# Reordering the first three loads of an eight-core decoder step

## The chip, the cores and the metric

The kernel runs on the 8 cores of one Trainium2 chip. Every core runs the same program on its own share of the tokens and reads its own copy of all weights. The time is device microseconds (us) of the slowest core, the median of the runs shown.

## What is computed

One step of a two-layer decoder trunk, for a prompt of 512 tokens and 8 sample streams of 4 tokens, in float32. Layer 0 mixes tokens by sliding-window attention, layer 1 by a short gated convolution; both layers have a cross-attention into 256 memory tokens beside it and a squared-ReLU MLP after it.

```python
for i in range(DEPTH):                       # DEPTH = 2
    h = _rms_norm(x, p["norm_mix"][i])
    z = h @ (w_in_att if i == 0 else w_in_conv)      # 1024 -> 1536 or 2560
    o_self = attention(q, k, v) if i == 0 else gb * causal_conv(gc * u)
    o_x = _cross_attend(qx, mem_k[i], mem_v[i])
    x = x + concatenate([o_self, o_x]) @ w_out[i]    # 1024 -> 1024
    hm = _rms_norm(x, norm_mlp[i])
    x = x + square(relu(hm @ w_up[i])) @ w_down[i]   # 1024 -> 4096 -> 1024
```

## The kernel before

A core has 70 rows of activations (64 prompt tokens, 4 sample tokens, 2 halo rows). So few rows make the weights the work: each core streams 92 units of weights, 128 x 2048 float32 (1 MB) each, in the order in which they are used, through 12 buffers `w_stage`. To keep float32 accuracy with the faster matrix format, each unit is split in two: ScalarE (ACT) writes the rounded part `w_hi` (a copy, which the profile puts under line 759), VectorE (DVE) the remainder `w_lo` (line 1091), and TensorE (PE) does three products per 128 rows of the unit (lines 369 to 371): hi by hi, lo by hi, hi by lo. The activations are transposed on PE, multiplied by the norm's gains on DVE (`xT_g`), and split the same way into `xT_hi` (ACT) and `xT_lo` (DVE). `w_hi` has four buffers; a `w_stage` buffer is loaded anew when PE has used the unit (`w_used`).

Each engine has its instructions in a fixed order, written out by hand, and waits on semaphores. Transfers are issued by SyncE (SP) in one list (lines 294 to 336): x (`xm`, 70 x 1024, 280 KB), unit 0 in two halves of its columns (a row of 4 KB out of every row of 8 KB; `w_first` is signalled by the first half), `xhalo` (512 KB), units 1 and 2, a part of `con_b`, unit 3, the memory tokens and so on. ScalarE issues one transfer at the start (line 856): `con_a` (128 rows of 712 bytes: norm gains and the identity for the transposes). It is a queue of its own beside SP's.

The opening goes like this. PE multiplies zeros (`run_still`, lines 424 and 425), waits for x and con_a (lines 429 and 430), transposes x in two parts (line 354), multiplies zeros 12 times more, and then waits for the split of unit 0. ACT does `x_hi` twice (lines 857 and 858), then in its order the four quarters of unit 0 (lines 859 to 862), the squares of x and of the halo, `halo_hi`, unit 1 in two halves (lines 869 to 878), two roots, unit 2 (line 882), the reading of the first panel "kv" when PE has finished it (lines 884 to 886), and unit 3 (line 887). Everything in that list before an item must be done before it starts. DVE follows with the remainders.

Of the kernel before, what the change touches and what calls it, by code (L numbers as in the profile page):

```python
# [24 lines left out]
T = OWN + ST + HALO  # L25
# [14 lines left out]
UNIT = KU * NW  # L40
# [46 lines left out]
def build_kernel(nc, xm, xh, mem, wst, ca, cb, kcT, vc, xkT, xv, o_y, o_kv, o_kc, o_vc, o_m, o_cv):  # L87
# [4 lines left out]
    def place(name, shape, dt=f32, at=None):  # L92
        size = (int(np.prod(shape[1:])) * 4 + 31) // 32 * 32
        where = top[0] if at is None else at
        if at is None:
            top[0] += size
            assert top[0] <= nc.sbuf_usable_end, (name, top[0], nc.sbuf_usable_end)
        return nc.alloc_sbuf_tensor_at(name, shape, dt, offset=where), where


    w_stage, w_lo = [], []
# [5 lines left out]
    x, _ = place("x", [128, D])  # L107
# [75 lines left out]
    with ExitStack() as ctx:  # L183
        def sem(name):
            return ctx.enter_context(nc.semaphore(name))
# [5 lines left out]
        ld = {n: sem("ld_" + n) for n in ("x", "ca", "xh", "mem", "cb", "cb_rest", "masks", "kc", "vc", "xk", "xv")}  # L191
        w_in = [sem(f"w_in{i}") for i in range(NSTG)]
        w_his, w_los, w_used = (sem(n) for n in ("w_his", "w_los", "w_used"))
        w_first, w_first_hi, w_first_lo, w_half_hi, w_half_lo, still_set = (sem(n) for n in ("w_first", "w_first_hi", "w_first_lo", "w_half_hi", "w_half_lo", "still_set"))
# [91 lines left out]
        @block.sync  # L286
        def _(sp):
            def weights(n):

                if n >= NSTG:  # L290
                    sp.wait_ge(w_used, n - NSTG + 1)
                sp.dma_start(w_stage[n % NSTG][:, :], wst[n]).then_inc(w_in[n % NSTG], 16)

            sp.dma_start(x[0:T, :], xm).then_inc(ld["x"], 16)
            for j in range(2):
                w = slice(j * 2 * NW, (j + 1) * 2 * NW)
                sp.dma_start(w_stage[0][:, w], wst[0, :, w]).then_inc(w_in[0] if j else w_first, 16)
            sp.dma_start(xhalo[:, :], xh).then_inc(ld["xh"], 16)
            weights(1)
            weights(2)  # L300
            sp.dma_start(con_b[:, 0:B_FIRST], cb[:, 0:B_FIRST]).then_inc(ld["cb"], 16)
            weights(3)
            sp.dma_start(memx[:, :, :], mem).then_inc(ld["mem"], 16)
            weights(4)
            weights(5)
            sp.dma_start(con_b[:, B_FIRST:B_MSELF], cb[:, B_FIRST:B_MSELF]).then_inc(ld["cb_rest"], 16)
            for n in range(6, 8):
                weights(n)
            sp.wait_ge(tp_full, TP.index(("xh", 1)) + 1)
            sp.dma_start(kT[:, :, H + T:KEYS], kcT).then_inc(ld["kc"], 16)  # L310
            sp.dma_start(vcs[:, :], vc).then_inc(ld["vc"], 16)
            sp.dma_start(con_b[0:T, B_MSELF:B_N], cb[0:T, B_MSELF:B_N]).then_inc(ld["masks"], 16)
            weights(8)
            def cached_keys(l):
                sp.dma_start(mkT[:, :, NMEM:XKEYS], xkT[:, l]).then_inc(ld["xk"], 16)

            cached_keys(0)
            for n in range(9, NSTG):
                weights(n)

            sp.wait_ge(n_ssq, R_MEM + 2)
            sp.wait_ge(tp_full, TP.index(("mem", 3)) + 1)
            sp.dma_start(xvs[:, :, :, :], xv).then_inc(ld["xv"], 16)
            for n in range(NSTG, U_MEM[1] + 1 + NSTG):
                weights(n)

            sp.wait_ge(tp_full, TP.index(("sx0", 1)) + 1)
            cached_keys(1)
            for n in range(U_MEM[1] + 1 + NSTG, NU):
                weights(n)  # L330
            for i, (a, b) in enumerate(Y_PARTS):

                sp.wait_ge(x_add, 7 + i)
                sp.dma_start(o_y[:, a:b], x[0:T1, a:b]).then_inc(out_y, 16)
            sp.wait_ge(out_y, 16 * len(Y_PARTS))
            sp.wait_ge(out_a, 16 * 4)
# [420 lines left out]
        def _(act):  # L757
            def copy(out, in_, **kw):
                return act.activation(out, in_, ACT.Copy, **kw)  # L759
# [22 lines left out]
            def x_hi(key, h, rows=T):  # L782
                norm_hi((key, h), xT_hi[:, 4 * h:4 * h + 4, 0:rows], xT_g[:, 4 * h:4 * h + 4, 0:rows])
# [62 lines left out]
            def probs_out(kv):  # L846
# [6 lines left out]
                copy(pT[:, kv % 2, 0, :], bank[:, 0:GRP * T])  # L853
                copy(pT[0:T, kv % 2, 1, :], bank[0:T, GRP * T:2 * GRP * T]).then_inc(pt_s, 1)

            act.dma_start(con_a[:, :], ca).then_inc(ld["ca"], 16)
            x_hi("x", 0)
            x_hi("x", 1)
            for j in range(KU):
                w = slice(j * NW, (j + 1) * NW)  # L860
# [793 lines left out]
```

## Time and profile before

| | |
|---|---|
| median of 3 runs | 328.6 us (328.58 to 343.51) |
| the profiled execution, its own time | 328.69 us |
| its span, slowest core (core 1) | 326.9 us |
| spans of the 8 cores | 325.3 to 326.9 us |
| busy share: PE, DVE, ACT | 96%, 81%, 77% |
| moved by DMA | 101.22 MB, mean 310 GB/s |

The span runs from the first to the last instruction of a core; the profiled execution's own time holds 1.8 us more than the slowest core's span. In the 40 slices of the page each slice is 8.2 us long. TensorE's busy digit is 8 or 9 in all of them but the second and the last (7 and 5). The DMA digit is 7 in the first slice and 9 until the weights run out near the end; the GB/s of the first three slices are 178, 317 and 333.

### The profile page before, as it was taken

Reading aid. Unit: us, or ns where it says so; the run is one execution under the profiler, and the core shown is the slowest. Engines: PE = TensorE matmul, PEld = TensorE weight load, DVE = VectorE, ACT = ScalarE, POOL = GpSimd, SP = SyncE. Lnnn points to the kernel's source line nnn. Section 1 sums busy time; section 2 is a strip of 40 time slices with the busy share of each in tenths; the row PEclk is TensorE's granted clock in tenths of the full one; section 3 lists DMA queues with packets and bytes.
Section 4 is the critical chain, followed back from the end, with each engine's and each line's share of the span. In section 5 each row is a group of like instructions: output and inputs, shape, how many; then the busy total and the mean of one; then the engine's idle time right before and its main releaser. Section 6 shows DMA issues by size and latency. Waiting matters only on the chain.

```text
span 326.9 us, 4190 instructions; the slowest of 8 cores (325.3 to 326.9 us)
## 1 busy us (share of the span) xinstructions
PE 313.9 (96%) x1590; PEld 197.6 (60%) x1590; DVE 264.3 (81%) x271; ACT 251.4 (77%) x306; POOL 24.3 (7%) x39
## 2 busy tenths in 40 slices
PE   8798999999999999999999999899999999999995
PEld 3465687777656666666666555565566656656662
DVE  2569998886797879877978987899988987797782
ACT  2798889896788866966887698988878696679660
POOL 0030104411045000000000000000000000000000
PEclk9999999999999999999999999999999999999999
DMA  7999999999999999999999999999999999999101
GB/s 178 317 333 340 331 301 330 328 344 324 333 351 347 332 322 345 346 330 354 339 348 341 345 346 342 327 328 335 338 342 354 336 348 346 344 328 327 53 2 34
DMA packets 15891, 101.22 MB, mean 310 GB/s; under 512 B 1820, under 2 KB 3306, under 8 KB 4096
## 3 DMA queue, kind: packets, MB, share of 16 engines
q1 hardware_dynamic: 15456, 100.33, 91.4%
q0 software_dynamic: 272, 0.54, 0.4%
q8 instruction: 13, 0.21, 0.2%
q10 hardware_dynamic: 144, 0.09, 0.1%
q14 instruction: 6, 0.05, 0.0%
HBM read 100.14 MB, written 0.82 MB: 309 GB/s over the span
## 4 chain that ended last, share of the span: by engine, by line
PE 70%; DVE 14%; ACT 6%; DMA 6%; issue 2%; SPq 1%; DVEq 0%; ACTq 0%
PE acc L369 13%; PE acc L370 12%; PE acc L371 12%; PE dn L369 9%; PE dn L370 9%; PE dn L371 9%; DMA w_stage<-wst 6%; DVE w_lo L1091 5%; ACT w_hi L759 4%; DVE w_lo L1106 3%; PE tp L670 1%; PE tp L570 1%; DVE w_lo L1169 1%; ACT p_x L826 1%; DVE xT_lo L1117 1%
## 5 line engine op out<-in xcount | busy, mean ns | idle before, releaser
L1091 DVE TENSOR_TENSOR w_lo<-w_stage,w_hi 128x2048 fp32r<-128x2048 f32 x77 | 173.5, 2292 | 25.7 <-ACT w_hi L759 25.7
L759 ACT ACTIVATE w_hi<-w_stage 128x2048 fp32r<-128x2048 f32 (+2 forms) x94 | 165.7, 1799 | 7.5 <-PE acc L371 4.4
L369 PE MATMUL acc<-w_hi,xT_hi 128*70 128x512 f32 (+1 forms) x192 | 77.1, 401 | 5.0 <-DVE w_lo L1169 1.6
L370 PE MATMUL acc<-w_hi,xT_lo 128*70 128x512 f32 (+1 forms) x192 | 75.5, 393 | 0.0
L371 PE MATMUL acc<-w_lo,xT_hi 128*70 128x512 f32 (+1 forms) x192 | 75.5, 393 | 0.0
L369 PE MATMUL dn<-w_hi,uT_hi 128*70 128x512 f32 (+1 forms) x128 | 50.6, 396 | 0.0
L370 PE MATMUL dn<-w_hi,uT_lo 128*70 128x512 f32 (+1 forms) x128 | 50.4, 393 | 0.0
L371 PE MATMUL dn<-w_lo,uT_hi 128*70 128x512 f32 (+1 forms) x128 | 50.3, 393 | 0.0
L369 PEld LDWEIGHTS acc<-w_hi,xT_hi 128*70 128x70 f32 (+1 forms) x192 | 26.7, 139 | 24.1 <-issue 5.9
L371 PEld LDWEIGHTS acc<-w_lo,xT_hi 128*70 128x70 f32 (+1 forms) x192 | 26.7, 139 | 17.8
L370 PEld LDWEIGHTS acc<-w_hi,xT_lo 128*70 128x70 f32 (+1 forms) x192 | 26.7, 139 | 14.6
L759 ACT ACTIVATE uT_hi<-tp 128x280 fp32r<-128x280 f32 (+1 forms) x16 | 6.5, 404 | 34.4 <-PE tp L670 34.4
L371 PEld LDWEIGHTS dn<-w_lo,uT_hi 128*70 128x70 f32 (+1 forms) x128 | 17.8, 139 | 12.0
L370 PEld LDWEIGHTS dn<-w_hi,uT_lo 128*70 128x70 f32 (+1 forms) x128 | 17.8, 139 | 11.5
L369 PEld LDWEIGHTS dn<-w_hi,uT_hi 128*70 128x70 f32 (+1 forms) x128 | 17.7, 139 | 11.6
L1106 DVE TENSOR_TENSOR w_lo<-w_stage,w_hi 128x1024 fp32r<-128x1024 f32 x14 | 16.9, 1215 | 1.2 <-ACT w_hi L759 1.2
L369 PE MATMUL acc<-w_hi,mT_hi 128*128 128x512 f32 x32 | 13.6, 425 | 0.0
L369 PE MATMUL acc<-w_hi,oT_hi 128*70 128x512 f32 (+1 forms) x32 | 12.8, 399 | 0.4 <-DVE oT_lo L1289 0.4
L371 PE MATMUL acc<-w_lo,oT_hi 128*70 128x512 f32 (+1 forms) x32 | 12.6, 393 | 0.0
L370 PE MATMUL acc<-w_hi,oT_lo 128*70 128x512 f32 (+1 forms) x32 | 12.6, 393 | 0.0
L371 PE MATMUL acc<-w_lo,mT_hi 128*128 128x512 f32 x32 | 12.6, 392 | 0.0
L370 PE MATMUL acc<-w_hi,mT_lo 128*128 128x512 f32 x32 | 12.6, 392 | 0.0
(161 smaller groups left out, 333.6 us busy)
## 6 DMA issues: line engine op xcount, KB each, us to landing
w_stage<-wst SPq DMA_DIRECT2D x91, 1024.0 KB, 16.4
w_stage<-wst SPq DMA_DIRECT2D x2, 512.0 KB, 7.4
memx<-mem SPq DMA_DIRECT2D x1, 1024.0 KB, 19.9
xhalo<-xh SPq DMA_DIRECT2D x1, 512.0 KB, 9.7
mkT<-xkT SPq DMA_DIRECT2D x2, 256.0 KB, 19.8
xvs<-xv SPq DMA_DIRECT2D x1, 512.0 KB, 10.6
x<-xm SPq DMA_DIRECT2D x1, 280.0 KB
con_b<-cb SPq DMA_DIRECT2D x1, 192.0 KB, 14.5
```

The source lines that it names most:

```text
L369: pe.matmul(out, a_hi, w_hi[sh][:, w], start=(first and j == 0), stop=False)
L370: pe.matmul(out, a_lo, w_hi[sh][:, w], start=False, stop=False)
L371: mm = pe.matmul(out, a_hi, w_lo[sl][:, w], start=False, stop=(last and j == KU - 1))
L570: mm = pe.matmul(banks[p][0:T, a:b], qT[r, int(part > 0), c, :], kT[r, kv // 2, k:k + b - a], start=(part == 0), stop=(part == 2))
L670: mm = pe.transpose(bank[:, c * rows:(c + 1) * rows], u_act[0:rows, g % 2, c * 128:(c + 1) * 128], ident[0:rows, 0:rows])
L759: return act.activation(out, in_, ACT.Copy, **kw)
L826: return act.activation(dst, src, ACT.Exp, bias=smx[0:T, 0, stat:stat + 1], scale=-1.0, accum_out=smx[0:T, 1, stat:stat + 1])
L1091: ins = dve.tensor_tensor(w_lo[n % NSTG][:, :], w_stage[n % NSTG][:, :], w_hi[n % NHI][:, :].bitcast(f32), ALU.subtract)
L1106: ins = dve.tensor_tensor(w_lo[n % NSTG][:, w], w_stage[n % NSTG][:, w], w_hi[n % NHI][:, w].bitcast(f32), ALU.subtract)
L1117: dve.tensor_tensor(dst, src, hi.bitcast(f32), ALU.subtract).then_inc(n_lo, 1)
L1169: dve.tensor_tensor(w_lo[n][:, w], w_stage[n][:, w], w_hi[n % NHI][:, w].bitcast(f32), ALU.subtract).then_inc(w_los if j else w_half_lo, 1)
```

## The change

Unit 0 is stored in memory as its left half, whole, and then its right half, whole: each half is 512 KB without gaps, 128 rows of 4 KB. The two loads of it read these halves into the same places as before, and they now stand first in SyncE's list. x is issued by ScalarE, in front of con_a, on the queue that carried con_a alone. Nothing else is moved; the rows of both loads are still 4 KB long, and unit 0 is loaded nowhere else.

```diff
@@ SyncE @@
-            sp.dma_start(x[0:T, :], xm).then_inc(ld["x"], 16)
+            halves = wst[0:1].rearrange("o p w -> (o p w)").rearrange("(j p w) -> j p w", j=2, w=UNIT // 2)
             for j in range(2):
                 w = slice(j * 2 * NW, (j + 1) * 2 * NW)
-                sp.dma_start(w_stage[0][:, w], wst[0, :, w]).then_inc(w_in[0] if j else w_first, 16)
+                sp.dma_start(w_stage[0][:, w], halves[j]).then_inc(w_in[0] if j else w_first, 16)
             sp.dma_start(xhalo[:, :], xh).then_inc(ld["xh"], 16)
             weights(1)
@@ ScalarE @@
+            act.dma_start(x[0:T, :], xm).then_inc(ld["x"], 16)
             act.dma_start(con_a[:, :], ca).then_inc(ld["ca"], 16)
             x_hi("x", 0)
             x_hi("x", 1)
@@ host @@
+    wu[0] = np.concatenate([wu[0][:, 0:UNIT // 2].reshape(-1), wu[0][:, UNIT // 2:].reshape(-1)]).reshape(128, UNIT)
     wst = np.stack(wu)
```

## Rows read from the trace of the kernel before

**Rows 1.** Span and mean granted clock of single cores (three of eight).
```profile
core 1: 326.9 us, clock 0.999
core 3: 326.1 us, clock 0.998
core 6: 325.3 us, clock 0.999
```

**Rows 2.** Core 1, what SyncE waited for: us in total, times, longest.
```profile
SPq L292 <- PE acc L371: 151.9, 49, 12.3
```

**Rows 3.** Core 1, chain that ended last, in order of time: start us, us.
```profile
0.74 0.44 SPq L294
...
4.62 18.13 DMA w_stage<-wst
```

**Rows 4.** Core 1, ScalarE's timeline: start us, us, what, [idle before, releaser].
```profile
0.75 0.40 ACTq L856 DMA_DIRECT2D con_a<-ca  x1
...
6.25 0.80 ACT L759 ACTIVATE xT_hi<-xT_g 128x280 fp32r<-128x280 f32 x2 [3.79 <-DVE xT_g L1113]
8.29 2.38 ACT L759 ACTIVATE w_hi<-w_stage 128x512 fp32r<-128x512 f32 x4 [1.24 <-DMA w_stage<-wst]
...
14.99 2.02 ACT L759 ACTIVATE w_hi<-w_stage 128x1024 fp32r<-128x1024 f32 x2 [1.03 <-DMA w_stage<-wst]
...
21.38 0.67 ACT L759 ACTIVATE z<-acc,rstd 70x512 f32<-70x512 f32 x1
22.77 1.91 ACT L759 ACTIVATE w_hi<-w_stage 128x2048 fp32r<-128x2048 f32 x1 [0.72 <-DMA w_stage<-wst]
```

**Rows 5.** Core 6, ScalarE's timeline.
```profile
7.65 2.42 ACT L759 ACTIVATE w_hi<-w_stage 128x512 fp32r<-128x512 f32 x4 [1.43 <-DMA w_stage<-wst]
...
19.92 0.47 ACT L811 ACTIVATE s<-acc,rstd 70x256 f32<-70x256 f32 x1 [0.17 <-PE acc L371]
...
20.87 1.91 ACT L759 ACTIVATE w_hi<-w_stage 128x2048 fp32r<-128x2048 f32 x1
```

**Rows 6.** Core 3, ScalarE's timeline.
```profile
6.50 0.79 ACT L759 ACTIVATE xT_hi<-xT_g 128x280 fp32r<-128x280 f32 x2 [4.03 <-DVE xT_g L1113]
...
21.98 1.92 ACT L759 ACTIVATE w_hi<-w_stage 128x2048 fp32r<-128x2048 f32 x1 [0.65 <-DMA w_stage<-wst]
```

**Rows 7.** Core 1, TensorE's timeline, 0 to 10 us.
```profile
1.20 3.59 PE L425 MATMUL dn<-still 128*128 128x512 bf16 x8 [1.20 <-DVE still L1148]
4.99 0.92 PE L354 MATMUL tp<-con_a,x 70*128 70x70 f32 x8 [0.19 <-DMA con_a<-ca]
5.74 2.76 PE L425 MATMUL dn<-still 128*128 128x512 bf16 x12
9.79 0.42 PE L369 MATMUL acc<-w_hi,xT_hi 128*70 128x512 f32 x1 [1.30 <-DVE w_lo L1158]
```

**Rows 8.** Core 1, DMA queues in 0 to 4 us (packets, MB) and issues (KB, us to landing).
```profile
q1 hardware_dynamic: 107, 0.38, 40.7%
q10 hardware_dynamic: 134, 0.09, 8.3%
...
w_stage<-wst SPq DMA_DIRECT2D x2, 512.0 KB, 7.4
...
x<-xm SPq DMA_DIRECT2D x1, 280.0 KB
...
con_a<-ca ACTq DMA_DIRECT2D x1, 89.0 KB, 4.1
```

**Rows 9.** Core 2, busy time by stretch; last columns: PE clock, DMA share, GB/s.
```profile
4.00:6.00 2.00, 2.00 (x12) 1.31 (x11) 0.63 (x2) 0.14 (x1) 0.00 (x0) 1.00 1.09 133
...
8.00:10.00 2.00, 0.75 (x4) 0.27 (x3) 1.02 (x2) 1.52 (x3) 0.00 (x0) 1.00 1.05 412
```

**Rows 10.** Core 3, the same stretches.
```profile
4.00:6.00 2.00, 0.99 (x11) 0.57 (x10) 0.00 (x0) 0.00 (x0) 0.00 (x0) 1.00 1.03 289
...
8.00:10.00 2.00, 2.00 (x10) 0.89 (x8) 1.46 (x3) 1.32 (x3) 0.00 (x0) 1.00 1.03 299
```

## The prediction

> **What bounds the kernel now.** I read the spans by core first, then what SyncE waits for, then the chain that ended last, then the timelines of ScalarE and TensorE over the opening on several cores, and last the DMA views.
>
> In the body the transfers don't set the time: SyncE, which has to find a free buffer before each load, waited 151.9 us in 49 places for PE alone [rows 2], so weights lie ready and PE is the bound. Whatever the change does, it does in the first 23 us, and it counts only as far as it moves what the body hangs on.
>
> The chain of core 1 [rows 3] names that: from SyncE's first issue at 0.74 it runs into one wait of 18.13 us that begins at 4.62, the transfer of unit 3. ACT's split of unit 3 starts at 22.77, after 0.72 us of idle time that this transfer ended [rows 4]. From there on all cores need the same time. Span less start of that split: core 1 326.9 - 22.77 = 304.1, core 3 326.1 - 21.98 = 304.1, core 6 325.3 - 20.87 = 304.4 [rows 1, 4 to 6]. So the span is 304.25 (+- 0.15) plus the start of ACT's split of unit 3, and the question is only when the slowest core gets there.
>
> Three things can hold that start, and ACT's fixed order brings them together:
> - Unit 3's landing: it held cores 1 and 3 (idle time before the split ended by the DMA) [rows 4, 6].
> - Unit 1's split, plus what follows it on ACT up to the end of the reading of panel "kv": 21.38 + 0.67 - 14.99 = 7.06 us on core 1 [rows 4]. It would have let core 1 start at 22.05.
> - The chain of computation from the first split of unit 0. On core 6 ACT had to wait for PE's panel (0.17 us) and started unit 3 at once behind the reading, 20.87 - 7.65 = 13.2 us behind the first split of unit 0 [rows 5].
>
> So core 1, whose first split began at 8.29, could at best have reached 8.29 + 13.2 = 21.5. Where does 8.29 come from? The first half of unit 0 took 7.4 us from issue to landing, as the median of both halves [rows 8]; ACT had idled 1.24 us for it, because `x_hi` was over at 6.25 + 0.80 = 7.05 [rows 4]. So x had 1.24 us in hand on core 1, and the weights were late. I call the end of `x_hi` E. On core 3, E is 7.29 [rows 6].
>
> **The change, part by part.**
>
> *SyncE loses one issue.* x's issue takes 0.44 us of SyncE [rows 3]; every later issue on that queue (both halves, the halo, units 1 to 3, con_b, memory) comes that much earlier. While the queue has a backlog this is worth nothing; at most it is worth 0.44 us. I take 0 and keep 0.44 as the bound.
>
> *ACT gains one issue.* It costs ACT some 0.4 us (con_a's took 0.40) in a time when ACT had nothing to do: its idle time before `x_hi` was 3.79 us [rows 4]. It is hidden, but con_a's own issue moves from 0.75 to about 1.2, behind x.
>
> *Unit 0's first half goes ahead of x.* This is the aim of the edit, and here is its price. In the first 4 us core 1's queues moved 107 packets of SP's queue and 134 of ACT's [rows 8], side by side: 0.8 of a row of SP for one row of ACT. The two queues take turns at the same DMA engines. So x, now on ACT's queue, shares each turn with unit 0: its 70 rows of 4 KB let about 70 rows of unit 0 past. Then con_a's 128 rows follow on the same queue, and let past 0.8 x 128 = 102 rows at the measured ratio, 128 at most. In all 172 to 198 rows of 4 KB, 0.70 to 0.81 MB, where before only 0.38 - 0.29 = 0.09 MB of weights had moved by 4 us [rows 8]. So 0.61 to 0.72 MB more pass before con_a is in, and PE's transposes of x need both (at 4.99 its wait ended with con_a) [rows 7].
>
> The time for that depends on the rate. Cores 2 and 3 together read 133 + 289 = 422 GB/s in 4 to 6 us, while unit 0 was loaded, and 412 + 299 = 711 in 8 to 10, when mostly whole rows without gaps were read [rows 9, 10]. I read the early dip as the price of unit 0's gaps (half of each 8 KB), which the new layout takes away: some 310 to 355 GB/s for a core. Then x and con_a are 0.61 / 0.355 = 1.7 to 0.72 / 0.31 = 2.3 us later; I take 2.1. Lower bound: con_a's small rows go by threes between the weights' rows, so that about 110 rows, 0.36 MB net of the 0.09, pass: 1.0 us at 355 GB/s, 1.2 with part of con_a's later issue. Upper bound: the dip stays, and 0.66 MB go at 422 / 2 = 211 GB/s: 3.1 us.
>
> *What this does to E.* E moves by the same 2.1: core 1 to 9.15, core 3 to 9.39. The first half of unit 0 will be there before that, since it no longer queues behind x. So the wait changes hands: ACT waits for x and con_a instead of for unit 0, and unit 0 lies ready. Behind it on ACT is everything else of the opening, and DVE and PE behind ACT. PE's twelve multiplications of zeros move along with x (2.76 us from 5.74 on, over 1.29 us before the first product) and stay covered [rows 7].
>
> *What it does to units 1 to 3.* The bytes ahead of them are the same. They gain what the dip cost: 1.05 MB of unit 0 for each of two cores, about half of it at 422 GB/s rather than 711, is 1.05 / 0.422 - 1.05 / 0.711 = 1.0 us. Core 1's unit 3 would land near 21.8, and unit 1 near 14.0.
>
> *The sum.* Split of unit 3 at the latest of: E + 13.2 = 9.39 + 13.2 = 22.6 on core 3; unit 1's way, 14.0 + 7.06 = 21.1; unit 3's landing, 21.8. The first decides. Span 304.25 + 22.6 = 326.85 against 326.9 before. The profiled execution's own time was 328.69, 1.8 above its span, and the median 328.6, the same within 0.1. So: 326.85 + 1.8 = 328.6 us. About 1 us won on the transfers is given back by x; the cores come closer together, but the slowest stays where it was.
>
> *A rule beside it.* The rows show that the queues of SP and ACT alternate [rows 8]. The Trainium skill, in "DMA: Bandwidth & Descriptors", section "Issuing engines are not separate DMA queues", says the same in principle and adds that issuing from several engines saves only the sequencer's time to issue. By that alone the estimate would be x's issue time, and it speaks against a second path for x.
>
> **The rivals.**
>
> *x comes early enough, and the weights' gain stays.* For it: core 1's x had 1.24 us in hand, and the lower bound of its delay is 1.2. Against it: con_a now stands behind x on one queue. E on core 3 is then 7.29 + 1.2 = 8.5, its split 21.7, unit 3 lands at 21.8: span 326.0, 327.8 us.
>
> *Slower: the dip isn't due to the layout.* Then unit 0 crawls as before, but x and con_a crawl with it. Delay 3.1, E on core 3 10.39, split 23.6, span 327.85, 329.6 us. It decides from a delay of 22.77 - 13.2 - 7.29 = 2.3 us on; below that core 3 stays ahead of core 1's old start. For it: the dip may belong to any first read. Against it: while core 2 sped up to 412 its neighbour still had 299, and the pair only then reached 711 [rows 9, 10].
>
> *Only the issue time counts.* Nothing waits for x that matters, the bytes are the same, the dip stays, and unit 3 lands 0.44 earlier: 326.9 - 0.44 + 1.8 = 328.3 us. It is the skill's rule by itself; x's small reserve speaks against it.
>
> *TensorE's clock falls.* Between the first zeros and the transposes PE idled 0.2 us on core 1 (1.20 + 3.59 = 4.79 to 4.99) [rows 7]; with x 2.1 later it idles 2.3. The first eight multiplications of zeros took 0.45 us each, the later twelve 0.23 [rows 7]: half pace and full pace, as of 1.2 and 2.4 GHz (the granted clock is written as 1.00 in the stretches that I read [rows 9, 10]). If the pace falls in the gap, the twelve take 5.4 instead of 2.76 us and the first product comes up to 2.6 us later: 331 us. Against it: the longest gap that I see, 1.29 us, cost nothing.
>
> **How the numbers follow.** x takes over the bound, no visible change: 45%, 328.6 us, its own range 328.1 to 329.1. x early enough: 26%, 327.8. The dip stays: 20%, 329.6. Issue time alone: 4%, 328.3. The clock: 5%, 331. The range reaches from the early case, less 0.3 for the spread of the cores, to the dip's case plus 0.4: 327.5 to 330.0. About 2% (6.6 us) is what a measurement of this kernel can tell from no change, and no case comes near it: faster 1%, same 98%, slower 1%.
>
> **What would show it.** On ACT: `x_hi` ends near 9.2 to 9.4 and unit 0's split follows at once, with no wait for the DMA. On PE: the transposes start near 7.1, released by con_a. GB/s in 4 to 6 us: near 310 or more for a core if the layout was the cause, near 210 if not. Unit 3's split: 13.2 behind the first, with no wait for the DMA. I am wrong if ACT still idles for unit 0 (x was early), if unit 3's split again waits for its transfer, or if the span less its start is no longer 304.25.

## The result, and the profile after

| | before | changed |
|---|---|---|
| median of the runs | 328.62 us | 334.9 us (334.7 to 335.28) |
| ratio to before | 1 | 1.019, 95% interval 1.0174 to 1.0206 |
| span of the slowest core, profiled execution | 326.9 us (core 1) | 333.2 us (core 6) |
| spans of the 8 cores | 325.3 to 326.9 us | 331.2 to 333.2 us |

The change costs 6.3 us. 334.9 us lies outside the predicted range of 327.5 to 330.0, and the interval reaches across the 2% that no case of the prediction was to come near. Some executions, such as the one of the kernel before with 343.51 us, ran in a slower state of the chip, and the ratios here and below leave them out. All eight cores are later. Span and granted clock of three of them, changed kernel (as in [rows 1]):

```profile
core 1: 331.9 us, clock 1.000
core 5: 331.2 us, clock 0.990
core 6: 333.2 us, clock 1.000
```

The chain that ended last, core 6, in order of time (start, us, what; in [rows 3] its long piece was unit 3's transfer):

```profile
0.75 0.66 ACTq L856
...
1.44 9.46 DMA con_a<-ca
...
11.03 1.17 PE tp L354 x8
12.20 5.11 PE dn L425 x12
...
28.97 1.81 ACT w_hi L759
```

The piece of 18.13 us for unit 3 is gone. In its place stands `con_a`, a transfer of 89 KB that takes 9.46 us; right behind it stand the twelve multiplications of zeros, which take 5.11 us of the chain. ScalarE's timeline of the same core shows what this does to the two splits on which the prediction was built (start, us, what, idle time before and its releaser; the rows of before are [rows 4, 5]):

```profile
0.75 0.66 ACTq L856 DMA_DIRECT2D x<-xm  x1
1.44 0.37 ACTq L857 DMA_DIRECT2D con_a<-ca  x1
...
12.33 0.83 ACT L759 ACTIVATE xT_hi<-xT_g 128x280 fp32r<-128x280 f32 x2 [9.20 <-DVE xT_g L1114]
13.06 2.17 ACT L759 ACTIVATE w_hi<-w_stage 128x512 fp32r<-128x512 f32 x4
...
27.92 0.47 ACT L811 ACTIVATE s<-acc,rstd 70x256 f32<-70x256 f32 x1 [0.63 <-PE acc L371]
28.29 0.68 ACT L759 ACTIVATE z<-acc,rstd 70x512 f32<-70x512 f32 x1
28.86 1.91 ACT L759 ACTIVATE w_hi<-w_stage 128x2048 fp32r<-128x2048 f32 x1
```

ACT now idles 9.20 us before `x_hi` (3.79 on core 1 before). The split of unit 0 follows at once at 13.06 with no wait for a transfer: the weights lie ready. The split of unit 3 starts at 28.86, again with no wait for a transfer; before, the latest core started it at 22.77 [rows 4]. That is 6.1 us, nearly the whole loss: 333.2 - 326.9 = 6.3.

TensorE, core 6 (compare [rows 7]: the transposes began at 4.99, and twelve multiplications of zeros took 2.76 us):

```profile
1.20 3.59 PE L425 MATMUL dn<-still 128*128 128x512 bf16 x8 [1.20 <-DVE still L1149]
11.03 1.17 PE L354 MATMUL tp<-con_a,x 70*128 70x70 f32 x8 [6.24 <-DMA con_a<-ca]
11.99 5.32 PE L425 MATMUL dn<-still 128*128 128x512 bf16 x12
16.76 0.79 PE L369 MATMUL acc<-w_hi,xT_hi 128*70 128x512 f32 x1
```

TensorE stands still for 6.24 us, released by `con_a`, and then multiplies at half its pace: 0.44 us for a multiplication of zeros instead of 0.23. So the 6.1 us are two losses. The split of unit 0 at 13.06 plus the 13.2 us of [rows 5] would have brought the split of unit 3 to 26.26, 3.5 us later than 22.77. The other 2.6 us (28.86 - 26.26) are the same work on a slow TensorE: 15.8 us from split to split instead of 13.2 (14.8 to 15.8 on the eight cores).

DMA, core 6, from 0 to 11 us: queues (packets, MB, share) and issues (KB, median us from issue to landing); the rows of before are [rows 8], over 4 us.

```profile
q1 hardware_dynamic: 475, 1.95, 65.3%
q10 hardware_dynamic: 228, 0.38, 13.9%
...
w_stage<-wst SPq DMA_DIRECT2D x2, 512.0 KB, 7.0
...
con_a<-ca ACTq DMA_DIRECT2D x1, 89.0 KB, 9.5
```

By about the time `con_a` was in (10.9 us), SyncE's queue had moved 1.95 MB. The prediction let 0.70 to 0.81 MB pass. On the eight cores `con_a` took 8.4 to 9.5 us from its issue, against 3.5 to 4.6 before.

The same queues, first up to the end of x's packets, then from there to `con_a`'s landing:

```profile
q1 hardware_dynamic: 166, 0.63, 46.0%
q10 hardware_dynamic: 84, 0.29, 18.1%
...
q1 hardware_dynamic: 307, 1.29, 89.7%
q10 hardware_dynamic: 144, 0.09, 8.8%
```

ACT's queue (q10) carried x's 0.29 MB in the first stretch and `con_a`'s 0.09 MB in the second, and both times SyncE's queue (q1) moved far more beside it than turn for turn. On the eight cores x was in at 5.8 to 6.4 us, against 4.1 to 5.1 before, and `con_a` followed 3.6 to 4.6 us behind it, against 0.2 before.

### The profile page after: what moved, and what is told of

It is laid out like the page before. It is cut to its first block, busy times and chain, and to the rows that moved or that the text cites. A ratio compares the mean times of both kernels' runs of the same rounds, so it can differ in the third digit from the quotient of the medians.

```text
span 333.2 us, 4190 instructions; the slowest of 8 cores (331.2 to 333.2 us)
## 1 busy us (share of the span) xinstructions
PE 316.3 (95%) x1590; PEld 198.8 (60%) x1590; DVE 264.3 (79%) x271; ACT 250.8 (75%) x306; POOL 24.0 (7%) x39
## 4 chain that ended last, share of the span: by engine, by line
PE 73%; DVE 14%; ACT 7%; DMA 3%; issue 2%; ACTq 0%; DVEq 0%
PE acc L369 13%; PE acc L371 13%; PE acc L370 13%; PE dn L369 9%; PE dn L370 9%; PE dn L371 9%; DVE w_lo L1092 5%; ACT w_hi L759 4%; DMA con_a<-ca 3%; DVE w_lo L1107 3%; PE dn L425 2%; PE tp L670 1%; PE tp L570 1%; DVE w_lo L1170 1%; PE tp L354 1%
## 5 line engine op out<-in xcount | busy, mean ns | idle before, releaser
L759 ACT ACTIVATE xT_hi<-xT_g 128x280 fp32r<-128x280 f32 (+1 forms) x8 | 3.4, 436 | 14.1 <-DVE xT_g L1114 13.9
L1114 DVE TENSOR_TENSOR xT_g<-tp,con_a 128x280 f32<-128x280 f32 (+1 forms) x8 | 3.5, 443 | 11.5 <-PE tp L354 11.5
```

Source lines behind the costliest of these rows:

```text
L1114: dve.tensor_tensor(dst, src, gain4(norm, h, rows), ALU.mult).then_inc(n_g, 1)
```

## The experiments

The theory to test, A: `con_a` is late because of the new order of issues, as bulk loads are now in front of it. Inside A three places were possible: unit 0 issued ahead of it, the loads that SyncE issues after unit 0, or `con_a`'s place behind x on one queue (the first expectation below has only this last one as its A). The rival B: it is the new layout of unit 0 that hurts. Beside both stands the clock: whether the second loss comes from TensorE's slow pace after its idle time. The diffs below are against the changed kernel unless said otherwise.

**1. The layout alone.** x goes back to the head of SyncE's list, and ACT issues `con_a` alone; the halves of unit 0 stay contiguous.

```diff
@@ SyncE @@
+            sp.dma_start(x[0:T, :], xm).then_inc(ld["x"], 16)
             for j in range(2):
@@ ScalarE @@
-            act.dma_start(x[0:T, :], xm).then_inc(ld["x"], 16)
             act.dma_start(con_a[:, :], ca).then_inc(ld["ca"], 16)
```

> Unit 0 in two contiguous halves, x again first on SyncE's queue, con_a alone on ScalarE's. Theory A (the loss comes from con_a standing behind x on ScalarE's queue, the layout is harmless and takes the dip of 4 to 6 us away): no loss; unit 3 lands some 0.5 to 1.0 us earlier on the slowest core, first split of unit 0 at 7 to 8 us; 327.6 to 328.2 us, and the GB/s of 4 to 6 us rise from 133 to 289 a core to some 290 or more. Theory B (the layout itself costs time, for example because all cores now read one dense region at once): the loss stays here, 331 us or more. Theory C (layout without effect): 328.6 us, dip as before.

Measured: 328.59 us, ratio 0.9992 (0.9981 to 1.0002). B falls: the layout costs nothing. The gain that A expected beside it, to 327.6 to 328.2 us, is missing too: by the total time the layout has no effect, as C said, though in the profiled execution seven of the eight spans fell to 325.1 to 325.6 us. What the eighth shows is in two timelines of TensorE, core 5 first, then core 6:

```profile
5.90 2.75 PE L426 MATMUL dn<-still 128*128 128x512 bf16 x12
...
5.97 5.03 PE L426 MATMUL dn<-still 128*128 128x512 bf16 x12
```

```profile
core 5: 325.1 us, clock 1.000
core 6: 326.8 us, clock 1.000
```

Core 6 ran at the slow pace here, although `con_a` was in by 5 us, and its 326.8 us set the time. Its split of unit 3 began at 22.50; on the other seven cores it began between 20.9 and 21.2 us (20.87 to 22.77 in [rows 4 to 6]).

The layout also was to cure the dip in the transfers of cores 2 and 3 between 4 and 6 us. Windows of core 2, then of core 3 (the last column is GB/s), with the layout alone:

```profile
4.00:6.00 2.00, 2.00 (x12) 1.13 (x11) 0.40 (x2) 0.00 (x0) 0.00 (x0) 1.00 0.91 182
...
4.00:6.00 2.00, 1.77 (x12) 0.89 (x11) 0.20 (x1) 0.00 (x0) 0.00 (x0) 1.00 1.02 221
```

and in the changed kernel:

```profile
4.00:6.00 2.00, 0.79 (x2) 0.00 (x0) 0.00 (x0) 0.00 (x0) 0.00 (x0) 1.00 1.00 293
...
4.00:6.00 2.00, 0.79 (x2) 0.00 (x0) 0.00 (x0) 0.00 (x0) 0.00 (x0) 1.00 1.14 286
```

182 + 221 = 403 GB/s with the new layout and the old order, hardly different from the 422 of before; 579 with both. These two cores mislead, though. In the same window all eight cores together (the sum of each one's line) moved 1589 GB/s before, 1833 with the layout alone and 2140 with both: the layout does take a part of the dip away, if far less than the 290 or more for a core that A expected (1833 / 8 = 229).

**2. The order alone.** Unit 0 lies in memory as before and is read with gaps; the order of issues is the changed one.

```diff
-                sp.dma_start(w_stage[0][:, w], halves[j]).then_inc(w_in[0] if j else w_first, 16)
+                sp.dma_start(w_stage[0][:, w], wst[0, :, w]).then_inc(w_in[0] if j else w_first, 16)
```

> Unit 0 strided as before, x on ScalarE's queue ahead of con_a as in the change. Theory A: the whole loss is here, and somewhat more since unit 0's dip returns under x and con_a: con_a in at 10 to 12 us, 334.5 to 336.5 us. Theory B: no loss, 328 to 329 us.

Measured: 335.68 us, ratio 1.0207 (1.0192 to 1.0221). The order alone makes the whole loss, as A expected. TensorE (its first three transposes) and the DMA issues on core 6:

```profile
11.74 0.58 PE L353 MATMUL tp<-con_a,x 70*128 70x70 f32 x3 [6.95 <-DMA con_a<-ca]
```

```profile
con_a<-ca ACTq DMA_DIRECT2D x1, 89.0 KB, 10.2
```

Here cores 2 and 3 read 213 + 287 = 500 GB/s in 4 to 6 us, gaps and all, and all eight 2071 (1589 before, 2140 with both changes). So the greater part of the dip's cure is the order, as far as one execution of each tells.

**3. `con_a` ahead of x on ACT's queue.** The two issues of ACT change places.

```diff
-            act.dma_start(x[0:T, :], xm).then_inc(ld["x"], 16)
             act.dma_start(con_a[:, :], ca).then_inc(ld["ca"], 16)
+            act.dma_start(x[0:T, :], xm).then_inc(ld["x"], 16)
```

> As the changed kernel, but ScalarE issues con_a ahead of x. Theory A1 (only the taking of turns counts): con_a is in by 5, x's 70 rows share with unit 0 and land at 6 to 6.5 us, first split of unit 0 at 8 to 8.7; 328.0 to 328.6 us. Theory A2 (the second transfer on ScalarE's queue starts late whatever it is, because SyncE's big transfers are served in between): x's first rows start 1.5 us or more behind con_a's last and x lands at 8 or later, split of unit 0 at 10 or later, TensorE half as fast after the gap: 330 us or more.

Measured: 333.4 us, 1.0138 (1.0116 to 1.0159). TensorE now waits for x instead; cores 0 and 3:

```profile
7.51 1.20 PE L354 MATMUL tp<-con_a,x 70*128 70x70 f32 x8 [3.02 <-DMA x<-xm]
...
8.43 1.20 PE L354 MATMUL tp<-con_a,x 70*128 70x70 f32 x8 [3.64 <-DMA x<-xm]
```

`con_a` was in at 5.1 to 7.9 us, and the transposes, which now wait for x, began at 7.5 to 10.4. The one that is issued second comes late, and even `con_a`, issued at the same moment as unit 0 (0.74) and with nothing in front of it on its own queue, is 0.4 to 2.9 us later than before, core by core. A1 (328.0 to 328.6 us) falls. A2 has the time right, 330 us or more, but not its sign: x's first rows began at 4.0 to 4.8 us, before `con_a`'s last had moved, and not 1.5 us behind them. The order of the pair decides 1.5 us (334.9 - 333.4), not the loss.

**4. TensorE kept busy until `con_a` is in.** 30 multiplications of zeros instead of 8 at the head.

```diff
-            run_still(8)
+            run_still(30)
```

> As the changed kernel, but TensorE multiplies zeros 30 times instead of 8 before it waits for x and con_a, which fills most of its idle gap (4.8 to about 9.5 us). If the slow pace of TensorE after the gap is a loss of its own: con_a still in near 10 to 11, the 12 multiplications behind the transposes take 2.8 instead of 5.3 us, unit 3's split comes 13.2 instead of 15.8 us behind the first split of unit 0, and 332.3 us. If that pace is hidden: 334.9 us as the changed kernel.

Measured: 332.31 us, 1.0098 (1.0082 to 1.0114): 2.6 us less than the changed kernel, with `con_a` about as late (9.3 to 11.0 us). TensorE and then ScalarE on core 2, the slowest with 330.3 us:

```profile
1.19 8.09 PE L425 MATMUL dn<-still 128*128 128x512 bf16 x30 [1.19 <-DVE still L1149]
11.14 0.69 PE L354 MATMUL tp<-con_a,x 70*128 70x70 f32 x8 [1.86 <-DMA con_a<-ca]
11.67 2.54 PE L425 MATMUL dn<-still 128*128 128x512 bf16 x11
```

```profile
12.88 2.18 ACT L759 ACTIVATE w_hi<-w_stage 128x512 fp32r<-128x512 f32 x4
...
26.07 1.90 ACT L759 ACTIVATE w_hi<-w_stage 128x2048 fp32r<-128x2048 f32 x1
```

The zeros behind the transposes are back at 0.23 us each, and from split to split it is 26.07 - 12.88 = 13.2 us again, on all eight cores. That settles the second loss: it is TensorE's slow pace, 2.6 us, and it can be bought back without touching a transfer, by keeping TensorE at work in what was its idle time. The granted clock of the changed kernel, core 5 (second last but two columns: clock, DMA share, GB/s), says the same:

```profile
8.00:15.00 7.00, 5.01 (x19) 2.49 (x20) 4.02 (x8) 3.71 (x7) 0.00 (x0) 0.52 1.01 314
15.00:20.00 5.00, 4.20 (x23) 2.62 (x21) 1.96 (x4) 2.55 (x6) 2.27 (x9) 1.00 1.02 335
```

It was 0.52, about 1.2 GHz of 2.4, while these multiplications ran, and 1.00 afterwards. Core 6 shows the slow pace in its durations only; its mean clock is written as 1.000.

**5. `con_a` at the head of SyncE's list.** x alone stays on ACT's queue.

```diff
@@ SyncE @@
+            sp.dma_start(con_a[:, :], ca).then_inc(ld["ca"], 16)
             for j in range(2):
@@ ScalarE @@
-            act.dma_start(con_a[:, :], ca).then_inc(ld["ca"], 16)
```

> As the changed kernel, but con_a is issued by SyncE ahead of unit 0, and x is alone on ScalarE's queue. If the loss is con_a's late start as the second transfer of ScalarE's queue: con_a in by 5 us, x by 6.0 to 6.5 as in the changed kernel (it landed at 5.8 to 6.4 there), transposes at 6.5 instead of 10 to 11, split of unit 0 at 8.6 or so; 328 to 329.5 us, the upper end where TensorE is slow after its gap of 1.5 us on one core. If x's sharing with unit 0 is itself the larger part: 331 us or more.

Measured: 328.66 us, 0.9995 (0.9985 to 1.0004): the loss is gone. TensorE, core 0:

```profile
5.41 0.69 PE L355 MATMUL tp<-con_a,x 70*128 70x70 f32 x8 [0.61 <-DMA con_a<-ca]
```

x was in at 4.5 to 5.3 us (6.0 to 6.5 was expected) and `con_a` at 4.7 to 5.5. ACT's queue is no bad place for x; what hurts is a bulk load that is issued ahead of `con_a`. Unit 0's first half is issued at 1.21 us here, behind `con_a`, and at 0.74 in the changed kernel.

**6. Nothing behind unit 0 until `con_a` is in.** SyncE waits for `con_a` ahead of the halo's load.

```diff
+            sp.wait_ge(ld["ca"], 16)
             sp.dma_start(xhalo[:, :], xh).then_inc(ld["xh"], 16)
```

> As the changed kernel, but SyncE issues nothing behind the two halves of unit 0 until con_a is in; the total is far longer (everything else is late, 338 us or more) and only con_a's landing is of interest. If con_a starts late because SyncE's later transfers (halo, units 1 to 3) are served or prepared ahead of it: it lands at 7 us or before. If it starts late because of x ahead of it on its own queue, or of unit 0: 9 to 11 us as in the changed kernel.

Measured in one execution: 332.95 us, `con_a` in at 7.9 to 9.2 us. Core 0, what SyncE's queue had moved by 9.2 us, and `con_a`'s issue:

```profile
q1 hardware_dynamic: 288, 1.05, 37.7%
...
con_a<-ca ACTq DMA_DIRECT2D x1, 89.0 KB, 7.8
```

The expectation of the time missed: holding back everything behind unit 0 was to cost more than it brings, and the kernel is 2 us faster than the changed one. The landing lies between the two expected: the later loads make some 2 us of the lateness (9.9 to 10.9 in the changed kernel), the rest stays with unit 0 alone. And unit 0 goes through whole: its 1.05 MB had moved by 9.2 us, and on every core its second half landed about 0.2 us ahead of `con_a`.

**7. `con_a` on a third queue.** GpSimd issues it, x is alone on ACT's queue, unit 0 stays at the head of SyncE's.

```diff
@@ ScalarE @@
-            act.dma_start(con_a[:, :], ca).then_inc(ld["ca"], 16)
@@ GpSimd, at its start @@
+            pool.dma_start(con_a[:, :], ca).then_inc(ld["ca"], 16)
```

> As the changed kernel, but con_a is issued by GpSimd, so x is alone on ScalarE's queue, unit 0 is first on SyncE's, and con_a stands behind neither. If con_a's place behind x is needed for the loss: con_a in by 5 to 6 us, x at 5.8 to 6.4 as in the changed kernel, transposes near 6.5, first split of unit 0 near 8.6; 328.3 to 330 us (TensorE's gap of 1.7 us may slow it on some cores). If unit 0 in front is enough by itself: con_a at 8 us or later and 331 us or more.

Measured: 333.78 us, 1.0156 (1.0142 to 1.0171). GpSimd's issue on core 1, TensorE's wait for it, and the transfer in the list of issues:

```profile
1.28 0.71 POOL L1463 DMA_DIRECT2D con_a<-ca  x1 [0.83 <-POOLq L1635]
...
9.50 1.17 PE L354 MATMUL tp<-con_a,x 70*128 70x70 f32 x8 [4.71 <-DMA con_a<-ca]
```

```profile
q0 software_dynamic: 48, 0.09, 5.4%
...
con_a<-ca POOLq DMA_DIRECT2D x1, 89.0 KB, 8.1
```

`con_a` comes at 8.1 to 9.9 us, 6.8 to 8.6 us behind its issue, though it has its own queue (q0) and nothing in front of it there. Time and landing are those of the second expectation, unit 0 in front being enough by itself. That isn't shown by this run, however: GpSimd's queue is of another kind (`software_dynamic`), and in the kernel before its transfers take about as long, of whatever size. Core 1 of the kernel before:

```profile
o_m<-zm POOLq DMA_DIRECT2D x1, 128.0 KB, 8.2
...
o_cv<-z POOLq DMA_DIRECT2D x2, 6.0 KB, 6.5
```

These run beside the stream of weights, so they don't say what `con_a` would take on GpSimd's queue without unit 0 in front; no run has that. What the run does show is that GpSimd's queue is no remedy. The Trainium skill, in "DMA: Bandwidth & Descriptors", section "Issuing engines are not separate DMA queues", says that transfers of all issuing engines end up on the same 16 DMA engines and interleave there. Experiment 3 agrees: first on ACT's queue, `con_a` was still up to 2.9 us later than before, with unit 0 on SyncE's.

**8. Unit 0 held back instead.** x and then `con_a` on ACT's queue, and SyncE issues nothing until `con_a` is in.

```diff
+            sp.wait_ge(ld["ca"], 16)
             halves = wst[0:1].rearrange("o p w -> (o p w)").rearrange("(j p w) -> j p w", j=2, w=UNIT // 2)
```

> As the changed kernel, but SyncE issues unit 0 and everything behind it only when con_a is in, so ScalarE's queue (x, then con_a) has the DMA engines to itself. If con_a is late because unit 0 is in front of both and takes turns with them: x by 4.3 and con_a by 5 us. If a second transfer on ScalarE's queue starts late by itself: con_a 1.5 us or more behind x, at 6 us or later. The total time is longer since unit 0 starts some 4 us late (first split near 10, 329 to 331 us).

Measured in one execution: 332.36 us, 1.4 above the expected range; the weights are late now, and on cores 4 and 6, the slowest, another 2 us went lost behind unit 3's split (306.1 and 306.4 us from there instead of 304.25), for a reason that stays open. The point is the landing: x at 4.0 to 4.4 us, `con_a` at 4.2 to 4.55 on all cores. DMA issue and TensorE, core 0:

```profile
con_a<-ca ACTq DMA_DIRECT2D x1, 89.0 KB, 3.0
```

```profile
4.58 1.08 PE L355 MATMUL tp<-con_a,x 70*128 70x70 f32 x8
```

So being the second on ACT's queue costs nothing by itself; with unit 0 out of the way `con_a` is punctual. Together with before and experiment 3 this makes a table of `con_a`'s landing on ACT's queue:

| | `con_a` first on the queue | `con_a` behind x |
|---|---|---|
| SyncE's queue does not start with unit 0 | 4.25 to 5.3 us (before) | 4.2 to 4.55 (unit 0 held) |
| unit 0 at the head of SyncE's queue | 5.1 to 7.9 (experiment 3, issued with unit 0) | 9.9 to 10.9 (changed, issued 0.7 us behind it) |

Unit 0 at the head makes up to 2.9 us for a `con_a` that is issued with it, and some 5 to 6.5 us for one that is issued behind it and behind x. The place behind x costs only under unit 0. Whether it is the place or the 0.7 us of unit 0's head start, these runs don't part, as both change together in the second row.

**9 to 11. Getting something out of the layout.** Experiment 1 had one core at the slow pace. Two kernels take the layout alone and change the zeros: 10 at the head and 12 behind the transposes, or 10 and 8. The last gives the kernel before, with its old layout, the 10 and 8.

```diff
@@ layout alone, or the kernel before @@
-            run_still(8)
+            run_still(10)
@@ behind the transposes, in the second and the third @@
-            run_still(12)
+            run_still(8)
```

> The layout alone (x first on SyncE's queue) with 10 instead of 8 multiplications of zeros ahead of the transposes, so that TensorE doesn't idle before them. In layout_only seven cores spanned 325.1 to 325.6 us and one, whose TensorE was slow until 10.6 us, 326.8. If the idle time before the transposes is what keeps the pace low: all cores at 325.1 to 325.8, 327.3 us. If it isn't: 328.3 to 328.6 as layout_only.

> As layout_still_10_12, but 8 instead of 12 multiplications of zeros behind the transposes. If a core that is slow there loses its time in these multiplications (12 of them took 5.0 us instead of 2.8 on the one core), four fewer save 1.7 us of it: the slowest core at 326 or less, 327.3 to 327.8 us. If their loss keeps the pace low for the first products instead: 328.6 us or more.

> The kernel before with 10 and 8 instead of 8 and 12 multiplications of zeros, and nothing else. If the 0.27% that layout_still_10_8 gained comes from the layout once TensorE's pace is safe: no gain here, 328.6 to 328.9 us, since unit 3's landing still holds the slowest core at 22 to 22.8 us. If it comes from the multiplications: about 327.9 us here too.

Measured: 328.35 us, 0.9977 (0.9968 to 0.9987); 327.89 us, 0.9973 (0.9963 to 0.9982); and on the old layout 329.04 us, 1.0007 (0.9998 to 1.0016). The second is faster than the kernel before, by about 0.9 us. The zeros alone bring nothing, and the layout alone nothing that was measurable: it takes both. The likely reason is that the layout lets unit 3 land earlier on the slow cores, and that with 10 zeros at the head no core fell to the slow pace; that is argued from one profiled execution of each. Two expectations missed: with 10 and 12 the total was to be 327.3 us and all cores at 325.8 or less, and four zeros fewer were to help a slow core, of which there was none; between 10 and 12 and 10 and 8 the intervals overlap. (With 10 and 12, core 2's span of 326.7 was 1.5 longer than its split of unit 3 at 20.98 plus 304.25; what held it later stays open.) The split of unit 3 on core 1 shows the layout's share, first with layout and zeros, then with the zeros alone:

```profile
21.42 1.92 ACT L760 ACTIVATE w_hi<-w_stage 128x2048 fp32r<-128x2048 f32 x1 [0.64 <-DMA w_stage<-wst]
```

```profile
22.67 1.92 ACT L759 ACTIVATE w_hi<-w_stage 128x2048 fp32r<-128x2048 f32 x1 [1.05 <-DMA w_stage<-wst]
```

## Why the prediction was wrong

**The frame held.** Span = 304.25 + start of unit 3's split: 28.86 + 304.25 = 333.1 for a span of 333.2 on core 6, and 27.75 + 304.25 = 332.0 for 331.9 on core 1. It doesn't hold everywhere: cores 4 and 6 of experiment 8 and core 2 of experiment 9 took 1.5 to 2.2 us longer. The 13.2 us from the first split of unit 0 to that of unit 3 held too, where TensorE ran at full pace and no landing came later (all cores of experiment 4).

**The handover held in kind.** As predicted, the wait passes from unit 0 to x and `con_a`, unit 0 lies ready, and neither unit 0's nor unit 3's split waits for a transfer. But `x_hi` ends at 12.1 to 13.2 us, not at 9.2 to 9.4, and the twelve multiplications of zeros do not "stay covered": 5.11 us of them stand in core 6's chain.

**The step that failed** is the size of the delay: "In all 172 to 198 rows of 4 KB, 0.70 to 0.81 MB" and from that 2.1 us, 3.1 at most. It measured 5.2 us on core 1 (end of `x_hi` 12.28 against 7.05) and 5.8 on core 3 (13.11 against 7.29). Both terms of the sum were too small, and `con_a`'s the most. For x some 70 rows, 0.29 MB, were to pass; on core 6 it was 0.63 MB, and x came 1.2 to 2.4 us later than before, which alone uses up the 2.1. For `con_a` 102 to 128 rows, 0.42 to 0.52 MB, were to pass, 1.2 to 1.7 us at the rates of the prediction; it was 1.29 MB, and `con_a` came 3.6 to 4.6 us behind x. The rate was a smaller miss: 2140 / 8 = 268 GB/s for a core in 4 to 6 us, not 310 to 355.

The price of a turn had been read from [rows 8], where 107 packets of SyncE went beside 134 of ACT. In that row x and `con_a` were both issued at 0.74 to 0.75, with nothing in front of either; that this carries over to a transfer that is issued behind another queue's bulk load was assumed. Experiments 5 and 8 show the condition: `con_a` is punctual on either queue when no bulk load has been issued ahead of it (4.2 to 5.5 us). Experiment 6 shows how far it goes: with unit 0 alone in front all of its 256 rows pass first, more than the 172 to 198. The upper bound went wrong with it: it varied the rate at which the bytes pass, but let no more rows pass than the turns do.

**The clock was priced rightly and combined wrongly.** Its price, up to 2.6 us, is what experiment 4 gave back. But it stood as a rival at 5%, at 331 us, next to a delay of 2.1 us. The two belong together: the later `con_a` is, the longer TensorE idles. "The longest gap that I see, 1.29 us, cost nothing" said nothing of 6.24 us, nor of the 2.3 us that the prediction itself expected. The sum by the measured terms of core 6 is 3.5 + 2.6 = 6.1 us.

**The dip was read wrongly in the main.** "The price of unit 0's gaps" was to vanish with the layout. Over all eight cores the layout alone raises 1589 GB/s to 1833, the order alone to 2071, and both to 2140: most of it is the order. Cores 2 and 3, the two that the prediction read, show nothing of the layout's part (403 against 422). A gain on unit 3 was there (its split at 20.9 to 21.2 us on seven cores with the layout alone, against up to 22.77), but core 6 of experiment 1 shows that it is lost again where TensorE is at the slow pace.

**The rivals.** x early enough, and issue time alone, fall by the result itself: ACT idled 9.20 us ahead of `x_hi`. The dip's case is not what happened either, as the dip went (2140 GB/s), and its 329.6 us came from the same turn-taking. The sentence that no case comes near 2% was wrong because every case with a late x used that same ratio, and the clock's 2.6 us stood beside those cases instead of on top of them.

**What stays open** is why a small transfer beside a bulk load that is ahead of it gets less than its turn. On core 6 x's last row began at about 5.2 us and `con_a`'s first at 6.9; whether the DMA engines hold what was queued first, or the rows of a late transfer are prepared late, these runs don't tell apart. Nor do they part `con_a`'s place behind x from unit 0's head start.

## What to carry to other kernels

A small transfer that the first computation needs goes out ahead of every bulk load; another engine's queue is no way round one (first on ACT's queue, `con_a` still came up to 2.9 us later when unit 0 was issued with it, and on GpSimd's it took 6.8 to 8.6 us). Read a turn-taking ratio only for transfers in the situation that you price: issued together, or one behind the other's backlog. And when an opening wait grows, add what TensorE loses by idling to the wait itself, or keep it busy: 22 more multiplications of zeros gave back 2.6 of 6.3 us.

## What was not expected of the hardware

- `con_a`, 89 KB, takes 3.0 us from issue to landing beside x alone (experiment 8, core 0), 3.5 to 4.6 in the kernel before, and 6.5 to 10.7 when ACT issues it behind x and 0.7 us behind unit 0 (experiments 2, 4 and 6 and the changed kernel).
- A transfer that GpSimd issues takes 6.5 to 8.2 us from issue to landing in the kernel before (core 1), be it 6 KB or 128 KB.
- TensorE can stay at the slow pace on one core without a long wait: core 6 in experiment 1 had idled 0.22 us between zeros and transposes and still needed 5.03 us for twelve multiplications, while core 5, which had idled 0.59, needed 2.75; core 6 of experiment 5 took 4.64 us behind 0.21 us of idle time. In the profiled executions of experiments 9 to 11, with ten zeros at the head instead of eight, no core did so (core 6: 1.89 us for eight in experiment 10); what tells the cores apart stays open.
